# An eight-core decoder trunk: the second half's S5 outputs are read into the buffer of the mixer's tables

**Trace summary.** How to read it: one execution, slowest core, us unless ns; L and a number is a source line. 1 busy time by engine, 2 the same in 40 slices (tenths; PEclk the granted TensorE clock), 3 DMA queues, 4 the chain that set the end, 5 groups by cost and what they waited for, 6 DMA issues and landing times.

```text
span 2444.9 us, 34526 instructions; the slowest of 8 cores (2424.8 to 2444.9 us)
## 1 busy us (share of the span) xinstructions
PE 2306.6 (94%) x11136; PEld 1059.3 (43%) x11353; DVE 1296.0 (53%) x2371; ACT 992.9 (41%) x1540; POOL 332.3 (14%) x468
## 2 busy tenths in 40 slices
PE   2899999999989999999999999999998998999997
PEld 0344444444434444444444444444443443444446
DVE  4489455246888462743282125388365881275215
ACT  3524344133774551531171126354476452343111
POOL 0000221012000003100400120001200000330111
PEclk9999999999989999999999999999999998999999
DMA  8766778755646666666754456845767555369532
GB/s 241 160 149 163 144 153 168 156 111 123 155 119 139 147 137 132 145 151 144 137 115 76 71 85 143 167 97 115 141 147 186 114 120 92 62 109 203 104 55 75
DMA packets 143650, 320.95 MB, mean 131 GB/s; under 512 B 54113, under 2 KB 56545, under 8 KB 143474
## 3 DMA queue, kind: packets, MB, share of 16 engines
q0 software_dynamic: 50400, 161.67, 41.1%
q1 hardware_dynamic: 93074, 157.06, 21.2%
HBM read 445.41 MB, written 36.49 MB: 197 GB/s over the span
## 4 chain that ended last, share of the span: by engine, by line
PE 73%; DVE 12%; DMA 5%; issue 5%; ACT 3%; SPq 2%; DVEq 0%; ACTq 0%; POOLq 0%; POOL 0%
PE ps L381 73%; DVE xT_sb L397 5%; SPq L425 2%; DMA xT_sb<-xT 2%; DVE HB L397 2%; DMA ring<-win_r 1%; DVE Yreg L402 1%; DVE Ureg L402 1%; DMA ring<-ada_r 1%; DVE Ureg L397 1%; ACT xT_sb L392 1%; DVE Yreg L397 1%; DMA HB<-Yd_scr 1%; ACT rstd L392 1%; DMA Yd_scr<-xT_sb 1%
## 5 line engine op out<-in xcount | busy, mean ns | idle before, releaser
L381 PE MATMUL ps<-HB,ring 128*128 128x512 bf16 x3505 | 810.1, 384 | 29.5 <-DMA HB<-Yd_scr 7.3
L381 PE MATMUL ps<-HA,ring 128*128 128x512 bf16 x3001 | 688.0, 383 | 43.0 <-DMA ring<-win_r 27.5
L381 PEld LDWEIGHTS ps<-HB,ring 128*128 128x128 bf16 x3584 | 349.3, 99 | 455.0 <-issue 50.5
L381 PE MATMUL ps<-Ureg,ring 128*128 128x512 bf16 x2412 | 540.8, 379 | 3.9 <-DMA ring<-wout_r 1.0
L397 DVE TENSOR_TENSOR Ureg<-ps,Ureg 128x512 bf16<-128x512 f32 (+1 forms) x368 | 253.5, 689 | 515.4 <-PE ps L381 458.5
L392 ACT ACTIVATE Ureg<-ps 128x512 bf16<-128x512 f32 (+1 forms) x400 | 237.2, 595 | 595.7 <-PE ps L381 584.4
L381 PEld LDWEIGHTS ps<-HA,ring 128*128 128x128 bf16 x3072 | 298.9, 98 | 401.9 <-issue 55.5
L381 PEld LDWEIGHTS ps<-Ureg,ring 128*128 128x128 bf16 x2464 | 240.1, 98 | 288.9 <-issue 2.3
L392 ACT ACTIVATE Yreg<-ps 128x512 f32<-128x512 f32 (+2 forms) x184 | 105.7, 576 | 453.5 <-PE ps L381 442.4
L425 POOL DMA_DIRECT2D ring<-win_r x176 | 93.6, 532 | 1190.4 <-PE ps L381 1107.1
L397 DVE TENSOR_TENSOR sqt<-ps,Yreg 128x512 bf16<-128x512 f32 (+1 forms) x119 | 78.2, 658 | 283.4 <-ACT Yreg L392 280.8
(11 more groups left out here) (134 smaller groups left out, 1341.6 us busy)
## 6 DMA issues: line engine op xcount, KB each, us to landing
ring<-win_r POOLq DMA_DIRECT2D x176, 512.0 KB, 6.0
ring<-ada_r SPq DMA_DIRECT2D x128, 512.0 KB, 4.5
ring<-wout_r POOLq DMA_DIRECT2D x112, 352.0 KB, 5.1
Xs_scr<-xT_sb SPq DMA_DIRECT2D x24, 512.0 KB, 7.9
xT_sb<-Xs_scr SPq DMA_DIRECT2D x24, 512.0 KB, 5.6
xT_sb<-xT SPq DMA_DIRECT2D x32, 256.0 KB, 10.2
ring<-glu_r POOLq DMA_DIRECT2D x16, 512.0 KB, 5.6
outT<-xT_sb SPq DMA_DIRECT2D x24, 256.0 KB, 8.8
```

The costliest lines, as they stand in the source:

```text
L381: P.op("pe", lambda e: e.matmul(o.ap, l.ap, r.ap, start=start, stop=stop), reads=keys(l, r), writes=keys(o), cost=max(0.8 * l.n, r.n / 2.4 ...
```

**Starting point.**

- time, three runs: 2441.58 us median (2439.23, 2441.58, 2654.42)
- profiled execution: 2446.51 us; span of its slowest core 2444.9 us
- spans of the 8 cores: 2424.8 to 2444.9 us
- granted TensorE clock, mean of a core: 0.983 to 0.988
- TensorE busy: 2306.6 us (94%)
- VectorE / ScalarE / GpSimd busy: 53% / 41% / 14%
- chain that ended last: PE 73%, DVE 12%, DMA 5%, issue 5%, ACT 3%

**Task.**

```python
def sublayer(x, fn, mod_k, g_pre, g_post, res_weight):
    shift, scale, gate = mod_k[:, 0, None, :], mod_k[:, 1, None, :], mod_k[:, 2, None, :]
    h = rmsnorm(x, g_pre) * (1.0 + scale) + shift
    y = rmsnorm(fn(h), g_post)
    return x + res_weight * gate * y

def swiglu(h, w_in, w_out):
    a, b = jnp.split(h @ w_in, 2, axis=-1)
    return (jax.nn.silu(a) * b) @ w_out

def s5_mixer(u, ...):      # 64 groups of 16 channels, complex state of 64 per group
...
    _, states = lax.associative_scan(combine, (a_seq, bu), axis=1)
    y = jnp.einsum('gnp,bsgp->bsgn', cmat, states).real.reshape(bsz, s_len, SSM_WIDTH)
    y = y + d_skip.astype(F32) * uf
    g = jax.nn.gelu(y).astype(u.dtype)
    a, b = jnp.split(g @ w_glu, 2, axis=-1)
    return a * jax.nn.sigmoid(b)

# layer l: swiglu (half step), mixer (layer 0: pool and spatial gating; layer 1: s5), swiglu (half step)
```

**Patch.**

`load_g(p)` writes its reads to `H[p]` in place of `H[0]`, and `glu` takes p and reads `H[p]`. For half 0 nothing changes. For half 1 the outputs of the mixer now go to `H[1]` (HA), which held the tables of `s5(1)`, and no longer to `H[0]` (HB), which holds h of (5, 0).

```diff
         def load_g(p):
             gv = Yd[p].rearrange("(m j q) c -> m q j c", j=8, q=128)
             for k in range(8):
-                dma("sp", H[0].b(k * 2048, [[128, 8], [1, 128]]), gv[k], ("g", k), bat(), 262144,
+                dma("sp", H[p].b(k * 2048, [[128, 8], [1, 128]]), gv[k], ("g", k), bat(), 262144,
                     reads=[("Yd%d" % p, k * GRAN, (k + 1) * GRAN)])
                 P.ops[-1]["order"].add(y_end[0])
 
-        def glu(yb, each=None, chain=False):
+        def glu(p, yb, each=None, chain=False):
...
-                            mm(PS(bank), rb(slot, k * 256 + which * 128), H[0].b(k * 2048 + nn * 1024, [[1, 512]]), start=(k == 0), stop=(k == 7))
+                            mm(PS(bank), rb(slot, k * 256 + which * 128), H[p].b(k * 2048 + nn * 1024, [[1, 512]]), start=(k == 0), stop=(k == 7))
...
         load_g(0)
-        glu(U, lambda j, a: reload(0, [j], a))
+        glu(0, U, lambda j, a: reload(0, [j], a))
...
         load_g(1)
-        glu(X, chain=True)
+        glu(1, X, chain=True)
```

**Estimate beforehand.** TensorE was taken to bound the kernel around the change, with the vector engine's scan beside it. Of up to 11.8 us saved, 10 were counted: 2441.6 less 10, given as 2431.5 us, range 2426 to 2440.

**Effect.** The edit hardly moved the run time (-0.38%).

| | before | after |
|---|---|---|
| median time, us | 2441.58 | 2433.77 |
| ratio after / before, 95% interval | | 0.9962 [0.9953, 0.9971] |
| spans of the 8 cores in the profiled execution, us | 2424.8 to 2444.9 | 2410.8 to 2434.4 |
| TensorE busy on the slowest core | 94% | 95% |
| first matmul of the `wout(5, 0)` column to the GLU's first GpSimd sum, us: least, mean, greatest of the 8 cores | 27.7, 31.1, 34.5 | 22.51, 22.52, 22.52 |

The medians are over all runs; 1 of the 11 before and 2 of the 11 after fell in a slower state (in those two, four cores showed a mean clock of 0.88 to 0.91), and the ratio, like all ratios and times of the experiments, leaves such runs out; without them the medians are 2441.40 and 2433.02 us. The ratio is 9.3 us of 2441.58 (7.1 to 11.5 us by the interval). The last row of the table is read from the timelines of all cores.

A forecast was written before the change was run, and what follows sets the result against it.

The forecast's parts named there:

- The reads would start some 13 us earlier, at the stores: Second half's `load_g(1)`: reads into HA wait only for the mixer's last matmuls and stores, starting near 2033 instead of 2046.28.
- They would take the same 20.5 us and land about when TensorE arrives: Second half's reads: landing near 2053.5, or 2057 if the last store or weight loads hold them up.
- The discount from 11.8 to 10 us: Gain at the GLU's start: 10 us counted, since reads beside other loads may land a microsecond or two late.
- Up to 11.8 us go: GLU's first 32 matmuls after the `wout` column: 18.8 us falls to 7.0 us at the later stretch's pace.
- the slow matmuls behind the pause: Among the GLU's first 32 matmuls: 446 ns each at granted clock 0.70, against 219 ns in the stretch behind.
- The 1.41 us for ScalarE would go too: End of the GLU's first 32 matmuls: a 1.41 us wait for ScalarE, counted within the 18.8 us.
- What follows (the norm, the last FFN) moves with the end of the GLU: After the GLU: norm and last FFN hang on its end and move with it.
- The strongest way to a slower kernel: Reads fall on `win(5, 0)` and `wout(5, 0)` weight loads, changed order adds waits: some 7 us, 2448 us; slower by over 2%: 0.01.

**Why the prediction was right.**

The forecast was a gain of 10 us, 2431.5 us (2441.6 less 10 is 2431.6); measured were a median of 2433.77 us and, by the ratio of 0.9962 (interval 0.9953 to 0.9971), a gain of 9.3 us.

The main cause: the eight reads of the S5 mixer's outputs started when the outputs had been stored, and no longer when `win(5, 0)`, the first product of the last FFN, had read the last of its input h in their old target buffer, and TensorE no longer waited for them. Two kernels that both read into the new buffer and keep the old instruction order show it, run beside each other: with the reads held back until `win(5, 0)` had read h the kernel took 2437.4 us (0.9991 [0.9963, 1.0018] of the time before), and with the reads free to start early 2431.3 us (0.9969 [0.9952, 0.9986]). So the gain is the start of the reads and not the buffer as such.

"The stretch" is the time from the first matmul of the one `wout(5, 0)` column, which TensorE does behind `win(5, 0)`, to the GLU's first sum on GpSimd; the wait for the reads lay in it. It was 31.1 us in the mean of the cores and is 22.5 us.

- *The reads would start some 13 us earlier, at the stores.* Right. They began 12.6 to 15.4 us ahead of the `wout` column in place of 1.2 us, so 11.4 to 14.2 us earlier by that measure.
- *They would take the same 20.5 us and land about when TensorE arrives, perhaps a microsecond or two late.* Near on two cores, too careful on the others. From the start of the first read to the landing of the last it was at most 20.2 us on the slowest core and 20.5 us on one other, where the last read landed at least 1.9 and 1.6 us ahead of the GLU; on the other six it was at most 14.6 to 18.9 us, with 3.2 to 9.6 us to spare. No core waited for them. The discount from 11.8 to 10 us was taken for late landings, which did not occur.
- *Up to 11.8 us go: the waits, the slow matmuls behind the pause, and 1.41 us for ScalarE.* Right for the core that it was read from (core 2, the slowest before). The stretch was 34.5 us on that core and is 22.5 us on every core now: 12.0 us. But that was the worst of the eight; the others stood at 27.7 to 33.7 us, and the mean gain is 31.1 - 22.5 = 8.6 us. So the figure of 10 us was near the measured 9.3 us partly by luck: one core's waits stood for all, which was too much, and the discount, taken for another reason, happened to make up for it. In the mean of the cores the 8.6 us are 4.7 us of waits for the reads, 1.4 us of the wait for ScalarE and 2.5 us of slower matmuls behind the waits and small gaps. The slowest core before (core 2) was not the slowest after (core 1), so the time did not have to follow that one core's gain.
- *The 1.41 us for ScalarE would go too.* Right, and it is a matter of order, not of the buffer: with early reads and the old order it stayed (stretch 24.1 us), and only with the new order it went (22.5 us). The split of the 8.6 us is thus some 7.0 us (31.1 to 24.1) for the start of the reads, or 5.8 us if the kernel with the reads held back is taken for the start (29.9 to 24.1), and 1.6 us for the order, which the build-time scheduler chose because its model saw the reads land early. The whole times are too coarse to show the 1.6 us (ratios 0.9969 and 0.9962 with overlapping intervals).
- *What follows (the norm, the last FFN) moves with the end of the GLU.* Right within what can be told: 8.6 us in the stretch, 9.3 us (7.1 to 11.5) in the time.
- *The strongest way to a slower kernel: the early reads press the weight loads of `win(5, 0)` and `wout(5, 0)`.* It did not occur. In the 19 us in which the reads were issued and partly landed TensorE was busy for 19.00 us on the slowest core (below), and leaving the reads out altogether did not shorten the stretch (22.5 us). A cost of the reads of some 0.1% elsewhere is neither shown nor excluded.

The stretch of the reads in the changed kernel, core 1:

```profile
2030.00:2049.00 19.00, 19.00 (x106) 8.92 (x106) 2.77 (x4) 8.88 (x13) 1.05 (x2) 1.00 0.69 143
```

**What to carry to other kernels.**

In this kernel a load waits for the last reader of its target buffer as much as for its data: where the data is ready long before, look for a buffer whose readers come before the load's data anyway, since waiting for them costs nothing more. The Trainium skill's advice is to issue a DMA early, compute, and wait for it late ("DMA: Bandwidth & Descriptors", "Rules for kernel authors"). Here the earlier start was worth 0.31% with the old instruction order and 0.38% with the order that the scheduler then chose, two figures whose intervals overlap. Read such a wait on all cores before summing it up: the profile's page shows the slowest core, and that one had the most to gain in this stretch (12.0 us against a mean of 8.6 us). And match the order of the consumers to the arrival: with late data, mixing the matmuls over four PSUM banks in the order of arrival that the scheduler's model expects had the shorter stretch (29.9 against 34.1 us); with data that is already there it cost 1.6 us.

**What the runs showed of the hardware.**

The same eight reads were issued faster when they started earlier. From the start of the first issue to that of the last 14.5 us passed before, in the mean of the cores (10.6 to 18.0), and 8.7 us after (6.5 to 11.2). It is the start and not the target buffer: read into the new buffer but held back, they needed 13.9 and 15.0 us in two kernels; early with the old instruction order, 7.9 us. Late, they ran beside the GLU's weight loads, at a DMA share of 0.83 on the slowest core from 2047 to 2057 and 0.97 from 2057.5 to 2066.9; early, at 0.69 on its slowest core from 2030 to 2049 and 0.96 behind it. What of that makes them faster was not isolated.

With no DMA wait in it the stretch, from the first matmul of the `wout(5, 0)` column to the GLU's first sum on GpSimd, is the same on all eight cores to 0.01 us (22.51 to 22.52, and 24.09 to 24.10 in the old instruction order), while before, with waits in it, the cores spread over 6.8 us (27.7 to 34.5). The spread of the cores in this stretch came with the waits for the reads and the slower matmuls behind them.
